# One x buffer with a second load, six weight slots, and the bf16 copies stored over three tiles

**Profile.** One profiled execution on the slowest core, in us unless ns is written; L12 is line 12 of the kernel. 1 busy time (PEld: TensorE's weight loads), 2 busy tenths in 40 slices (PEclk: granted clock), 3 DMA queues, 4 the chain that ended last, 5 costly groups with the idle time before them and its releaser, 6 DMA issues.

```text
span 3206.5 us, 54584 instructions; the slowest of 8 cores (3183.0 to 3206.5 us)
## 1 busy us (share of the span) xinstructions
PE 3106.5 (97%) x16865; PEld 1489.2 (46%) x16865; DVE 1826.3 (57%) x2941; ACT 1583.1 (49%) x3429; POOL 699.2 (22%) x796
## 2 busy tenths in 40 slices
PE   7887899999999999999999999999999999999997
PEld 3433444545444454444444444454444445444453
DVE  3444356665556655556665556655556665656654
ACT  5424526445363654536455463654536455453652
POOL 0121122122222212222122222212212122222213
PEclk9998999999999999999999999999999999999999
DMA  9996988667585576757657585675767657575552
GB/s 202 196 194 146 225 213 222 187 171 212 163 228 168 170 207 175 212 168 205 185 169 212 165 222 166 176 208 171 207 178 207 174 168 217 166 225 166 177 170 92
DMA packets 323080, 600.21 MB, mean 187 GB/s; under 512 B 246640, under 2 KB 246896, under 8 KB 266224
## 3 DMA queue, kind: packets, MB, share of 16 engines
q1 hardware_dynamic: 314592, 550.85, 58.3%
q0 software_dynamic: 8208, 45.88, 9.1%
HBM read 523.00 MB, written 60.82 MB: 182 GB/s over the span
## 4 chain that ended last, share of the span: by engine, by line
PE 89%; DMA 7%; issue 1%; ACT 1%; DVE 1%; POOL 1%; POOLq 0%; DVEq 0%; SPq 0%; ACTq 0%
PE ps_PB L276 52%; PE ps_PB L288 32%; DMA s_wslot<-wblk 4%; PE ps_PB L433 2%; DMA wsc<-s_wslot 1%; DMA s_wslot<-wsc 1%; PE ps_PB L373 1%; PE ps_PB L363 1%; PE ps_PB L347 1%; PE ps_PB L365 1%; DMA s_X<-x 0%; PE ps_PB L329 0%; PE ps_PB L331 0%; DMA s_vx<-s_hx 0%; POOL s_stat L1143 0%
## 5 line engine op out<-in xcount | busy, mean ns | idle before, releaser
L276 PE MATMUL ps_PB<-s_hT,s_wslot 128*128 128x512 bf16 x6144 | 1372.5, 380 | 10.5 <-DMA s_wslot<-wblk 6.2
L276 PEld LDWEIGHTS ps_PB<-s_hT,s_wslot 128*128 128x128 bf16 x6144 | 593.2, 98 | 696.0 <-issue 19.3
L288 PE MATMUL ps_PB<-s_wslot,s_hT 128*128 128x512 bf16 x3072 | 689.5, 381 | 17.2 <-DMA s_wslot<-wblk 15.5
L288 PEld LDWEIGHTS ps_PB<-s_wslot,s_hT 128*128 128x128 bf16 x3072 | 296.7, 98 | 362.2 <-issue 23.2
L660 ACT ACTIVATE s_A<-ps_PB 128x512 f32<-128x512 f32 x128 | 76.4, 597 | 546.0 <-PE ps_PB L276 546.0
L1143 POOL TENSOR_TENSOR s_stat<-s_stat,s_neghalf 128x1 f32<-128x1 f32 (+2 forms) x272 | 270.4, 994 | 44.7 <-POOL s_stat L1184 13.3
L882 DVE TENSOR_TENSOR s_Am<-ps_PB,s_trim 128x512 bf16<-128x512 f32 x128 | 82.5, 686 | 331.0 <-PE ps_PB L331 331.0
L288 PE MATMUL ps_PB<-s_wslot,s_vx 128*128 128x512 bf16 x1024 | 244.3, 382 | 10.9 <-DMA s_wslot<-wblk 9.2
L288 PE MATMUL ps_PB<-s_wslot,s_gz 128*128 128x512 bf16 x1024 | 226.8, 382 | 20.6 <-DMA s_wslot<-wblk 19.7
L276 PE MATMUL ps_PB<-s_A,s_wslot 128*128 128x512 bf16 x1024 | 223.9, 379 | 1.1 <-DMA s_wslot<-wblk 1.1
L276 PE MATMUL ps_PB<-s_gz,s_wslot 128*128 128x512 bf16 x1024 | 224.1, 379 | 0.4 <-DMA s_wslot<-wblk 0.4
(11 more groups left out here) (107 smaller groups left out, 3790.2 us busy)
## 6 DMA issues: line engine op xcount, KB each, us to landing
s_wslot<-wsc SPq DMA_DIRECT2D x377, 1024.0 KB, 5.9
s_wslot<-wblk POOLq DMA_DIRECT2D x39, 1024.0 KB, 18.1
s_X<-x SPq DMA_DIRECT2D x64, 512.0 KB, 10.2
y<-s_X SPq DMA_DIRECT2D x64, 512.0 KB, 11.0
wsc<-s_wslot SPq DMA_DIRECT2D x26, 1024.0 KB, 13.9
s_pT<-p POOLq DMA_DIRECT2D x16, 256.0 KB, 8.9
s_hT<-s_hx SPq DMA_TRANSPOSE x56, 4.2
s_vx<-s_hx SPq DMA_TRANSPOSE x56, 4.5
```

The costliest lines, as they stand in the source:

```text
L276: m = pe.matmul(PB[b][:, :], w[:, kc, cb * 128:(cb + 1) * 128], rhs[:, kc, :], start=kc == 0, stop=kc == 7)
L288: m = pe.matmul(PB[b][:, :], lhs[:, kc, tb * 128:(tb + 1) * 128], w[:, kc, :], start=kc == 0, stop=kc == 7)
```

**Timings so far.**

| What | Before |
|---|---|
| Time, median of 3 (lowest, highest) | 3207.7 us (3207.38, 3477.86) |
| Time of the profiled execution | 3208.01 us |
| Its span, slowest core (all cores) | 3206.5 us (3183.0 to 3206.5) |
| TensorE matmuls busy | 3106.5 us, 97% |
| VectorE, ScalarE, GpSimd busy | 1826.3, 1583.1, 699.2 us |
| DMA engines, plain and casting queue | 58.3% and 9.1% of the span |
| Share of the chain that ended last: TensorE, DMA | 89%, 7% |
| Casting loads, plain weight loads, stores of bf16 blocks | 39, 377, 26 |
| Eight transposes of TensorE, as the chain shows them | 0.45 us |
| DMA engines' mean busy share, 600 to 800 us | 0.68 |

**Reference program.**

```python
h = rms_norm(x, g_pre)
u, v, z_a, q, f, inp, z_b, a_a, a_b = jnp.split(h @ w_in, SPLIT_POINTS, axis=-1)   # nine times 1024 columns

y_a = gmlp_spatial_gating(gelu(u), gelu(v), ln_g, ln_b, w_s, b_s)      # chunks of 128 tokens
y_a = (y_a * silu(z_a)) @ w_branch_a

forget = lb + (1.0 - lb) * sigmoid(f)
o = hgrn2_chunked(silu(q) * 128 ** -0.5, 1.0 - forget, log(forget), inp)   # 8 heads of 128, carried state
y_b = (rms_norm(o, norm_g) * silu(z_b)) @ w_branch_b

merged = sigmoid(a_a) * y_a + sigmoid(a_b) * y_b
x = x + rms_norm(merged @ w_out, g_post)
e = p @ w_ple
gate = sigmoid(x @ w_ple_gate + b_ple_gate)
x = x + rms_norm(e * gate, g_ple)
```

**Patch.** The weight slots go from four to six. One x buffer replaces two: x is loaded for the norm of h, and the same rows are loaded a second time, after the norm has read them, for the residual sum. The bf16 copies are stored by three tiles: five blocks in the first, eight in the second, thirteen in the third; until its store a block is loaded with a cast at every use, which makes 56 casting loads. The first tile starts with half of the values' projection (INP), whose matmuls for 128 tokens follow the transposes of those tokens, and each of its x blocks gets its own norm factor. The transposes stay on TensorE for three tiles. The loads on the sync queue are issued six blocks ahead, at the use of the block that frees the slot. Setup constants pass through the wk buffers instead of the second x buffer. The diff, cut to its core (the renamed x buffer and semaphores elsewhere are left out):

```diff
...
 TT = 512
 NB = TT // 128
 NBLK = 26
-NSLOT = 4
+NSLOT = 6
 NBANK = 8
 
 BLK_U, BLK_V, BLK_ZA, BLK_Q, BLK_F, BLK_INP, BLK_ZB, BLK_AA, BLK_AB = range(0, 18, 2)
 BLK_WA, BLK_WB, BLK_WO, BLK_WG = 18, 20, 22, 24
-DMA_TILE = 2
+DMA_TILE = 3
 
 
 def build(nseq, T):
...
     wslot = [sb("wslot%d" % i, [128, 8, 512], BF16) for i in range(NSLOT)]
     hT = sb("hT", [128, 8, TT], BF16)
     hx = [sb("hx%d" % i, [128, D], BF16) for i in range(2)]
-    X = [sb("X%d" % i, [128, NB, D]) for i in range(2)]
+    X = sb("X", [128, NB, D])
     A = sb("A", [128, 8 * TT])
     QF = sb("QF", [128, 8, TT], BF16)
     KF = sb("KF", [128, NB, 8, 128], BF16)
...
     stream = []
     for g in range(NT + 1):
         new, old = g < NT, g > 0
-        if new:
+        if new and not old:
+            stream += [BLK_INP] + two(BLK_F) + [BLK_INP + 1]
+        elif new:
             stream += two(BLK_F)
         if old:
             stream += two(BLK_WO)
-        if new:
+        if new and old:
             stream += two(BLK_INP)
         if old:
             stream += two(BLK_WG)
...
     uses = {}
     for i, b in enumerate(stream):
         uses.setdefault(b, []).append(i)
-    stored_at = {b: u[min(b % 2, len(u) - 1)] for b, u in uses.items()}
+    store_tiles = (
+        [BLK_Q, BLK_ZA, BLK_ZA + 1, BLK_V, BLK_AB],
+        [BLK_WO, BLK_WO + 1, BLK_INP, BLK_WG, BLK_ZB, BLK_U, BLK_AA, BLK_WA],
+        [BLK_F, BLK_F + 1, BLK_INP + 1, BLK_WG + 1, BLK_Q + 1, BLK_ZB + 1, BLK_U + 1, BLK_V + 1, BLK_AA + 1,
+         BLK_AB + 1, BLK_WA + 1, BLK_WB, BLK_WB + 1],
+    )
+    stored_at = {}
+    for g, blks in enumerate(store_tiles):
+        for b in blks:
+            u = uses[b]
+            stored_at[b] = u[min(g - (1 if b >= BLK_WO else 0), len(u) - 1)]
 
     def is_cast(i):
         return i <= stored_at[stream[i]]
...
             m.then_inc(s_full[b], 1)
 
         pe.wait_ge(d_a, 16 * 2)
+        tr_h(0, 0)
+        tr_h(0, 1)
+        i, w = next_block()
         for tb in range(NB):
-            tr_h(0, tb)
+            wait_evac(("hT", 0, tb))
+            token_major_half("INP", 0, hT, 0, tb, w)
+            if tb + 2 < NB:
+                tr_h(0, tb + 2)
+        wdone[i] = fill[("INP", 0, 3, 0)]
 
         for g in range(NT + 1):
             new, old, nxt = g < NT, g > 0, g + 1 < NT
...
                 wdone[i0] = fill[("WO", g - 1, 3, 0)]
                 wdone[i1] = fill[("WO", g - 1, 3, 1)]
             if new:
-                for half in range(2):
+                for half in range(0 if old else 1, 2):
                     i, w = next_block()
                     for tb in range(NB):
                         token_major_half("INP", g, hT, half, tb, w)
...
                                        func=AF.Square, scale=128.0 ** -0.5, accum_out=st_o(c, 0)[:, j:j + 1])
             m.then_inc(s_osq, 1)
 
-        for tb in range(NB):
-            x_square(0, tb)
-        for tb in range(NB):
-            ev_h(0, tb)
+        x_square(0, 0)
+        x_square(0, 1)
+        ev_h(0, 0)
+        x_square(0, 2)
+        ev_h(0, 1)
+        x_square(0, 3)
+        ev_inp(0, 0)
+        ev_h(0, 2)
+        ev_inp(0, 1)
+        ev_h(0, 3)
+        ev_inp(0, 2)
+        ev_inp(0, 3)
         act.wait_ge(s_cD, 4)
         act.activation(out=lbsF, in_=lbdF, func=AF.Sigmoid, scale=-1.0).then_inc(s_cA, 1)
         act.wait_ge(s_cD, 5)
...
             dve.wait_ge(s_evac[b], n)
 
         def h_norm(g, tb):
-            if tb == 0:
-                dve.wait_ge(s_xr, g + 1)
+            if g == 0:
+                dve.wait_ge(s_xr, tb + 1)
+            elif tb == 0:
+                dve.wait_ge(s_xr, g + NB)
             if tb >= 2:
                 if by_dma(g):
                     dve.wait_ge(d_hT[tb - 2], n_dma(g))
                 else:
                     b, n = fill[("hT", g, tb - 2)]
                     dve.wait_ge(s_full[b], n)
-            dve.scalar_tensor_tensor(out=hx[tb % 2][:, :], in0=X[g % 2][:, tb, :], scalar=st_x(g, 2)[:, tb:tb + 1],
+            dve.scalar_tensor_tensor(out=hx[tb % 2][:, :], in0=X[:, tb, :], scalar=st_x(g, 2)[:, tb:tb + 1],
                                      in1=gpre_b[:, :], op0=ALU.mult, op1=ALU.mult).then_inc(s_hn, 1)
 
         def attn_add(g, tb):
             dve.wait_ge(s_wor, 4 * g + tb + 1)
+            dve.wait_ge(d_r[tb], 16 * (g + 1))
             for half in range(2):
                 sl = slice(half * 512, (half + 1) * 512)
                 b, n = fill[("WO", g, tb, half)]
...
         def x_rsqrt(g):
             pool.wait_ge(s_xsq, 4 * g + 4)
             pool.tensor_scalar(out=st_x(g, 1), in0=st_x(g, 0), scalar1=EPS, scalar2=None, op0=ALU.add).then_inc(s_xe, 1)
-            pool.wait_ge(s_xe, g + 1)
+            pool.wait_ge(s_xe, g + NB)
             rsqrt(st_x(g, 2), st_x(g, 1), 4).then_inc(s_xr, 1)
+
+        def first_x_rsqrt(tb):
+            pool.wait_ge(s_xsq, tb + 1)
+            pool.tensor_scalar(out=st_x(0, 1)[:, tb:tb + 1], in0=st_x(0, 0)[:, tb:tb + 1], scalar1=EPS, scalar2=None,
+                               op0=ALU.add).then_inc(s_xe, 1)
+            pool.wait_ge(s_xe, tb + 1)
+            rsqrt(st_x(0, 2)[:, tb:tb + 1], st_x(0, 1)[:, tb:tb + 1], 1).then_inc(s_xr, 1)
 
         def v_rsqrt(g, tb):
             k = 4 * g + tb
...
             rsqrt(st_o(c, 2), st_o(c, 1), 8).then_inc(s_or, 1)
 
         cast_load(0)
-        pool.wait_ge(d_x[0][2], 16)
+        pool.wait_ge(s_cD, 3)
+        first_x_rsqrt(0)
+        first_x_rsqrt(1)
         cast_load(1)
-        pool.wait_ge(s_cD, 3)
-        x_rsqrt(0)
-        cast_load(2)
-        cast_load(3)
+        first_x_rsqrt(2)
+        first_x_rsqrt(3)
+        for i in range(2, NSLOT):
+            cast_load(i)
         for g in range(NT + 1):
             new, old, nxt = g < NT, g > 0, g + 1 < NT
+            if not old:
+                casts_after(g, BLK_INP, (0,))
             casts_after(g, BLK_F)
             if old:
                 for tb in range(NB):
...
             for tb in range(NB):
                 if g >= 2:
                     sp.wait_ge(d_y[tb], 16 * (g - 1))
+                else:
+                    sp.wait_ge(s_hn, tb + 1)
                 r = g * TT + tb * 128
-                sp.dma_start(out=X[g % 2][:, tb, :], in_=x_d[r:r + 128, :]).then_inc(d_x[g % 2][tb], 16)
+                sp.dma_start(out=X[:, tb, :], in_=x_d[r:r + 128, :]).then_inc(d_x[tb], 16)
+
+        def reload_x(g, tb):
+            if g + 1 < NT:
+                sp.wait_ge(s_hn, 4 * (g + 1) + tb + 1)
+            else:
+                sp.wait_ge(d_y[tb], 16 * g)
+            r = g * TT + tb * 128
+            sp.dma_start(out=X[:, tb, :], in_=x_d[r:r + 128, :]).then_inc(d_r[tb], 16)
 
         def store_y(g):
             for tb in range(NB):
                 sp.wait_ge(s_y, 4 * g + tb + 1)
                 r = g * TT + tb * 128
-                sp.dma_start(out=y_d[r:r + 128, :], in_=X[g % 2][:, tb, :]).then_inc(d_y[tb], 16)
+                sp.dma_start(out=y_d[r:r + 128, :], in_=X[:, tb, :]).then_inc(d_y[tb], 16)
 
         def turn_h(g, tb):
             if g < NT and by_dma(g):
...
                 sp.wait_ge(s_on, 4 * g + c + 1)
                 sp.dma_start_transpose(out=obT[:, :, c * 128:(c + 1) * 128], in_=szb[:, c, :]).then_inc(d_oT[c], 16)
 
-        load_x(0)
+        sp.dma_start(out=X[:, 0, :], in_=x_d[0:128, :]).then_inc(d_x[0], 16)
         sp.dma_start(out=gpre_b[:, :], in_=gpre_d).then_inc(d_a, 16)
         sp.dma_start(out=ident[:, :], in_=ident_d).then_inc(d_a, 16)
-        for dst, src in ((X[1][:, 0, 640:656], lbl_d), (X[1][:, 0, 0:512], wsT_d), (X[1][:, 0, 512:640], triu_d),
-                         (X[1][:, 1, 0:512], bs_d)):
+        for tb in range(1, NB):
+            sp.dma_start(out=X[:, tb, :], in_=x_d[tb * 128:(tb + 1) * 128, :]).then_inc(d_x[tb], 16)
+        for dst, src in ((wk[0][:, 640:656], lbl_d), (wk[0][:, 0:512], wsT_d), (wk[0][:, 512:640], triu_d),
+                         (wk[1][:, 0:512], bs_d)):
             sp.dma_start(out=dst, in_=src).then_inc(d_s, 16)
         for dst, src in ((small[:, 0:24], vecF_d), (rmask[:, :], rmask_d), (trim[:, :], trim_d)):
             sp.dma_start(out=dst, in_=src).then_inc(d_c, 16)
...
         i = 0
         for g in range(NT + 1):
             new, old, nxt = g < NT, g > 0, g + 1 < NT
-            n_blk = (22 if new else 0) + (4 if old else 0)
-            for k in range(n_blk):
-                if k == 1 and new:
-                    turn_h(g, 2)
-                if k == 2 and new:
-                    turn_h(g, 3)
-                if new and old:
-                    if k == 8:
+            for blk in stream[slot_start(g):slot_start(g + 1)]:
+                if is_stored(i):
+                    store_w(i)
+                if old and new:
+                    if blk == BLK_INP:
                         turn_x1(g - 1, 0)
                         turn_x1(g - 1, 1)
                         turn_x1(g - 1, 2)
-                    if k == 9:
```

(82 more changed lines are left out.)

**Outcome.** The edit hardly moved the run time (-0.33%).

| What | Before | Changed |
|---|---|---|
| Median of 6 | 3208.27 us | 3200.78 us |
| Lowest | 3206.99 us | 3192.71 us |
| Ratio to before, 95% interval | | 0.9967 [0.9953, 0.9981] |
| The same kernel again, in other runs | | 0.9948 [0.9928, 0.9968] |

The change makes the kernel faster by 0.3% (0.5% in the repetition), about 11 to 17 us of 3208. The forecast was 3165 us, 43 us faster.

A forecast was written before the change was run, and what follows sets the result against it. TensorE was taken to bound the kernel from the third tile on, with transfers limiting the first tile. First tile 15 and second 35 us won, third 7 us lost: 3208 - 15 - 35 + 7 = 3165 us, range 3143 to 3190.

The forecast's parts named there:

- The later tiles stay as they are: Tiles after the third: 2 MB more per tile are 6 us of engines busy 65% of the time; no change.
- the feared 3 us in each tile: Sync queue, fifteen later tiles: x's load behind y's store holds back weight loads, giving 3210 us; slower given 0.03.
- The second tile wins 35 us: Second tile, about 249 us before: six slots and fewer stores hide the chain of store, cast and matmuls; 35 us won.
- The first tile wins 15 us: First tile, limited by transfers: five stores instead of eleven, x loaded again, earlier first rows worth little; 15 us won.
- 17 us for six stores less 6 us for x: First tile's transfers: six stores fewer save 17 us, the reload of x costs back some 6 us.
- The third tile loses 7 us for transposes and some us of waits: Third tile: 13 casts and 13 stores, about 190 us of transfers; 16 transpose groups at 0.45 us lose 7 us.

**Why the prediction was wrong, and where it was right.**

The main cause of the outcome: six weight slots and fewer stores in the first two tiles bring the third tile forward from 460.1 to 426.1 us (medians of the eight cores), and the third tile, which now has thirteen stores of bf16 blocks and thirteen casts (loads of float32 weights that GpSimd issues) instead of two of each, then takes 214.2 us instead of 192.7. Of 34 us won 21.5 are given back, and the kernel is 11 to 17 us faster instead of 43. The steps below are terms of the forecast's sum, 3208 - 15 - 35 + 7 = 3165 us. A tile runs from the first eviction of its forget gate to that of the next.

- **The later tiles stay as they are.** Right. From the fourth tile on a tile takes 192 us before and after. The second load of x and the wait of its first load for the store of y cost nothing there, so the feared 3 us in each tile did not come.
- **The second tile wins 35 us.** Right as to the mechanism, and near in size: it went from 238.1 to 208.9 us, 29 us as medians of the cores, and from 247.2 to 210.3 us, 37 us, on the slowest core, whose rows the forecast had read. With four slots and all else changed it takes 242.5 us, and with six slots and the old stores 229.8 us. Neither part alone comes near: up to the start of the third tile, with the rest of the change beside it, the slots alone win 11 us, the moved stores alone 5 us, both 34.
- **The first tile wins 15 us.** Wrong: it won 3.5 us. The forecast's own terms, 17 us for six stores less 6 us for x, give 11 and not 15, and the tile's end before was read as 216 us where the slowest core shows 220.5. The step that failed was to price the tile by the time of its transfers alone. GpSimd issues the casts in order and computes the norm factors between them. It stood 36.3 us on a cast whose slot was still being stored (that store took 43.9 us to land), the factor behind it came late, and TensorE waited 12.6 us. With that factor computed ahead of the cast, the second tile starts at 201.9 us, 18.5 us before the kernel before, so the gain was there. But then the second tile takes 7.7 us longer, and TensorE's waits for cast weights in it are 13.0 to 16.9 us instead of 3.8 to 9.9. The forecast counted the two gains as independent, and they are not. With four slots instead of six GpSimd's stop was 21.3 us, TensorE did not wait for the factor, and the second tile started at 211.5 us: so with the rest of the change in place the two slots cost the first tile 5 us.
- **The third tile loses 7 us for transposes and some us of waits.** Wrong, and the step that cost most: it loses 21.5 us. The sizes named in it were near. Transposes and the single x buffer cost 4.8 us, and the transfers, 0.86 of 217 us, are 187 us where 190 were estimated. That these fit into 200 us was taken to mean that they cost little, and the sum put the waits at nothing. The eleven stores and casts that it has more than before cost 16.7 us. On the slowest core GpSimd stood 72.5 us behind stores and the sync queue 30.1 us, norm factors came late (VectorE waited 13.7 and 7.8 us for them), and the turned rows for the fourth tile came 8.0 us after TensorE could use them. Issuing each store of that tile one block earlier, with the same bytes, takes those waits of VectorE away and the tile to 204.6 us, and the kernel to 3180 us, 27 us below the kernel before on the same chip where the changed kernel is 16 us below. So 9.6 of the 16.7 us are shown to come from the order of the queues. With eleven of its thirteen stores and as many casts taken out, the third tile takes 197.5 us and TensorE waits for nothing.

The waits in order were read off the issuing queues. The Trainium skill says in "DMA: Bandwidth & Descriptors", section "Anatomy of one DMA — SWDGE (gpsimd) path", that DMA engines do not wait on semaphores, and that any such wait happens on the issuing sequencer before the transfer is dispatched. By that, the traces agree: idle times of 36.3 and 24.2 us stand on GpSimd and of 10.3 us on the sync queue, before the issue, and other work of the same queue moves with them.

What stays open: with the stores one block earlier the third tile still takes 7 us more than the 197.5 with two stores. TensorE then waits in it for the turned rows of the fourth tile alone, 3.4 to 8.7 us on the eight cores, and no store stands in the chain that leads there on the slowest core; the turns themselves landed after 10.1 to 12.6 us, where they took 6.7 us with fewer transfers in the tile. That speaks for the load of the DMA engines, but no run took that load away alone. Whether earlier stores and the earlier factor add up was not run.

Nor did moving eleven more stores and casts into the third tile win anything by itself: with six slots and the stores in two tiles as before, the ratio to before is 0.9958, between the 0.9967 and the 0.9948 of the changed kernel.

**What to carry to other kernels.**

When setup work is moved to a later stage, price it there by each in-order queue as well as by bytes: list what stands behind every wait for a landing, above all short computations that TensorE needs soon, and put the store or the short computation ahead of that wait. A tile whose transfers filled 0.86 of its time lost 16.7 us to them here, and with the same bytes in another order, at 0.94, some 7 us. So the share alone does not price it. Gains in neighbouring stages that draw on the same transfers should be added only after asking whether the second would have hidden the first.

**What had not been expected of the hardware.**

In the profiled execution of the changed kernel two cores of one die had a granted clock of 0.81 from 40 to 300 us, and 0.79 to 0.81 in every slice of 20 and 40 us of it, so neither the 1.2 nor the 2.4 GHz level, while TensorE was busy nearly all of the time. Core 2:

```profile
40.00:300.00 260.00, 258.01 (x1220) 117.62 (x1219) 125.09 (x211) 126.47 (x245) 48.23 (x68) 0.81 0.94 182
```

Its third tile began at 443.7 us and that of core 5 on the other die at 418.7. A busy share near 100% in the page was here partly slower matmuls. What set it off was not tried.

The other surprise is the waits' own price in clock: where TensorE had waited 8.0 us for turned rows, up to 642 us, the granted clock from 640 to 650 us on that core was 0.76, a mean over 1.2 and 2.4 GHz: it was 0.50 up to 644 us, while TensorE stood idle and for the first 2 us of its work, and 1.00 again from 646 us. So such a wait costs more than its own length. In the third tile of this core the matmuls were busy for 203.3 us at a mean clock of 0.97, and as many matmuls for 197.0 us at 1.00 where TensorE waited for nothing.
